# Gate tiles two per ring slot, cache pages over two queues, and layer 0's recurrence parameters begun under the first norm

**Trace summary.** The page is one execution under the profiler, slowest core; times in us unless marked ns, Lnnn a source line. Parts: engine busy times, 40 slices in busy tenths (PEclk is TensorE's granted clock), DMA queues, the critical chain, the costliest instruction groups (busy, mean ns, idle before and its releaser), DMA issues.

```text
span 2378.9 us, 29851 instructions
## 1 busy us (share of the span) xinstructions
PE 2076.4 (87%) x11240; PEld 1764.7 (74%) x11244; DVE 700.3 (29%) x1885; ACT 410.7 (17%) x823; POOL 186.3 (8%) x298
## 2 busy tenths in 40 slices
PE   7994735989999999998996449799999999999993
PEld 6783423868888888887773337688999999999982
DVE  5789450131330134012783501321000000000005
ACT  4420521021000000004214301211101101101112
POOL 1251100100002000200022000010000000000100
PEclk9996777989999999999977769799999999999995
DMA  4694212512225122513153122044576676667742
GB/s 145 137 236 150 69 47 72 201 42 68 71 78 159 60 71 74 149 59 114 67 110 89 45 79 72 20 147 149 195 251 208 213 233 219 213 218 235 243 151 84
DMA packets 107867, 311.60 MB, mean 131 GB/s; under 512 B 14592, under 2 KB 39904, under 8 KB 106560
## 3 DMA queue, kind: packets, MB, share of 16 engines
q1 hardware_dynamic: 84528, 229.00, 29.2%
q0 software_dynamic: 23248, 81.37, 12.4%
HBM read 264.22 MB, written 43.73 MB: 129 GB/s over the span
## 4 chain that ended last, share of the span: by engine, by line
PE 74%; DVE 8%; SPq 7%; issue 5%; DMA 2%; ACT 2%; POOL 0%; POOLq 0%; DVEq 0%; ACTq 0%
PE pair L677 37%; PE pair L1142 27%; PE pair L699 3%; SPq L391 2%; SPq L390 2%; DMA phase<-ssm_t 2%; PE pair L1097 1%; DVE acc L1591 1%; PE pair L827 1%; PE pair L823 1%; DVE phase L1590 1%; ACT x_res L1210 1%; SPq L389 1%; DVE kin L1561 1%; PE pair L1134 1%
## 5 line engine op out<-in xcount | busy, mean ns | idle before, releaser
L677 PE MATMUL pair<-x_res,ring 128*128 128x272 f32 (+2 forms) x2816 | 658.4, 396 | 22.5 <-ACT x_res L1210 19.7
L1142 PE MATMUL pair<-phase,ring 128*128 128x176 f32 x4224 | 635.0, 313 | 8.6 <-DVE phase L2015 7.7
L677 PEld LDWEIGHTS pair<-x_res,ring 128*128 128x128 f32 x2816 | 539.1, 192 | 136.9 <-issue 24.4
L1142 PEld LDWEIGHTS pair<-phase,ring 128*128 128x128 f32 x4224 | 631.8, 191 | 10.7 <-issue 10.6
L677 PE MATMUL pair<-phase,ring 128*128 128x272 f32 x832 | 193.8, 393 | 0.0
L677 PEld LDWEIGHTS pair<-phase,ring 128*128 128x128 f32 x832 | 158.3, 190 | 32.5 <-issue 0.4
L677 PE MATMUL pair<-acc,ring 128*128 128x272 f32 x256 | 64.3, 415 | 116.3 <-DMA ring<-w_glu_t 116.3
L2015 DVE TENSOR_TENSOR phase<-sg,pair 128x176 f32<-128x176 f32 x88 | 29.7, 338 | 437.3 <-ACT sg L1509 437.3
L677 PEld LDWEIGHTS pair<-acc,ring 128*128 128x128 f32 x256 | 51.5, 203 | 128.4 <-issue 117.1
L677 PE MATMUL pair<-cat,ring 128*128 128x272 f32 x512 | 119.6, 397 | 2.4 <-ACT cat L1435 2.4
L677 PEld LDWEIGHTS pair<-cat,ring 128*128 128x128 f32 x512 | 98.5, 193 | 23.1 <-ACT cat L1435 2.8
(11 more groups left out here) (388 smaller groups left out, 1799.0 us busy)
## 6 DMA issues: line engine op xcount, KB each, us to landing
ring<-w_gu_t SPq DMA_DIRECT2D x220, 512.0 KB, 4.0
ring<-w_dn_t SPq DMA_DIRECT2D x80, 704.0 KB, 4.2
ring<-w_in_t SPq DMA_DIRECT2D x28, 512.0 KB, 3.9
phase<-s_scratch POOLq DMA_DIRECT2D x8, 1444.0 KB, 7.5
ring<-w_ple_t SPq DMA_DIRECT2D x16, 640.0 KB, 3.9
s_scratch<-phase POOLq DMA_DIRECT2D x16, 512.0 KB, 5.8
ring<-w_out_t SPq DMA_DIRECT2D x16, 512.0 KB, 5.4
gathered_x<-phase POOLq DMA_DIRECT2D x12, 512.0 KB, 11.0
```

What stands on the lines that cost most here:

```text
L677: last = mm(pair[s][0:rows, 512 * half:512 * half + b - a], w(kc), rhs(kc)[:, a:b], start=(i == 0), stop=(i == len(kcs) - 1))
L1142: last = mm(pair[s][:, 512 * j:512 * j + CAP], w[:, 128 * kc:128 * kc + 128], src[:, kc, :], start=(kc == 0), stop=(kc == kn_ - 1))
```

**Starting point.**

| what | us |
|---|---|
| median of three runs (lowest, highest) | 2377.7 (2374.53, 2385.37) |
| the profiled execution's own time | 2380.44 |
| its span | 2378.9 |
| PE busy in the span | 2076.4 |
| DVE / ACT / POOL busy | 700.3 / 410.7 / 186.3 |

**Change tried.**

- **GLU.** Tiles of one gate and one value lie side by side in one slot: four loads of 512 KB instead of eight of 256 KB, all issued before any page. A pair of products raises `jobs_begun` once.
- **Pages.** `c_i` for sequences 4 to 7 gets its own place in PT's later half and is loaded right after `c_i` for 0 to 3, when all spills are through. After `outputs(3)` SP loads `c_k` for both halves and then `w_out`. POOL loads `c_v`, after the y it brings back from DRAM; the second half of it goes to `acc` once the first index product is done.
- **Parameters.** In layer 0 POOL loads `par` of half 1 before anything else and `par` of half 2 (in its own buffer, in `q`) soon after. ACT does `step_exp(1)`, `radius(1)`, `angle(1)` before the norm; DVE runs two steps of `params(1)` before the norm's subtraction and one, with the real part of the B powers, before its reciprocal. `params(2)` follows `params(1)` at once. PE's `b_transposes` and `kernel_taps` of both halves come between `w_in(1)` and `w_in(5)`; `spill(0, 1)` follows `spill(0, 0)`.
- **Block 2.** Its logits lie where block 1's are not, for heads of i = 0 and 1; `biased(2)` waits for `transposes(1)` at i = 2 only. `exps(1)` goes ahead of `y_evict(3)` and `mixed_out(0)`.

```diff
@@ block 2's places
+            if b == 2:
+                at = (0, 3072, 1024, 1792)[h % 4] + w * (h // 4)
@@ SP
-                for m in range(5):
-                    load(n + m, 512, io["w_glu_t"][l, GLU[m]])
+                for j in range(4):
+                    load(n + j, 1024, io["w_glu_t"][l, 2 * j:2 * j + 2].rearrange("m p c -> p m c"))
...
-                load_pages_x(l, 0, io["c_i"], pages_in[0])
+                load_pages_x(sp, l, 0, io["c_i"], pages_in[0])
+                sp.wait_ge(spill_bt, 32 * (2 * l + 2))
+                sp.wait_ge(spill_cp, 64 * (2 * l + 2))
+                sp.wait_ge(spill_e, 96 * (2 * l + 2))
+                sp.wait_ge(spill_tp, 32 * (2 * l + 2))
+                load_pages(sp, l, 1, pgI, io["c_i"], pages_in[1])
                 sp.wait_ge(core_done, 4 * l + 4)
                 sp.wait_ge(y_mm, 4 * l + 4)
-                load_pages(l, 1, pgI, io["c_i"], pages_in[1])
-                load_pages(l, 0, pgK, io["c_k"], pages_k[0])
-                load_pages(l, 0, pgV, io["c_v"], pages_v[0])
-                sp.wait_ge(si_mm, 2 * l + 2)
-                load_pages_x(l, 1, io["c_k"], pages_k[1])
-                load_pages(l, 1, pgI, io["c_v"], pages_v[1])
-                for m in range(5, 8):
-                    load(n + m, 512, io["w_glu_t"][l, GLU[m]])
+                for r in range(2):
+                    load_pages(sp, l, r, pgK[r], io["c_k"], pages_k[r])
@@ POOL
+            pool.dma_start(pars[0].rearrange("p f e -> p (f e)"), io["ssm_t"][0, 0]).then_inc(par_in, 16)
             pool.wait_ge(x_in[KC // 2 - 2], 32)
...
-            pool.dma_start(ph[:, par_at:par_at + HP * PAR_F], io["ssm_t"][0, 0]).then_inc(par_in, 16)
+            pool.wait_ge(par_in, 16)
+            pool.dma_start(pars[1].rearrange("p f e -> p (f e)"), io["ssm_t"][0, 1]).then_inc(par_in, 16)
             pool.wait_ge(f_ready, 1)
             pool.dma_start(fdram.ap(), frow[0:NH, :].unsqueeze(1).to_broadcast([NH, 128, BW])).then_inc(f_out, 16)
...
             spill(0, 0)
+            spill(0, 1)
+            pool.wait_ge(f_out, 16)
+            pool.wait_ge(spill_e, 96 * 2)
+            pool.dma_start(rbias[:, :, :], bass.AP(fdram, 127, [[BW - 1, 128], [128 * BW, NH], [1, SEQ]])).then_inc(rbias_in, 16)
...
+                load_pages(pool, l, 0, pgV, io["c_v"], pages_v[0])
+                pool.wait_ge(si_mm, 2 * l + 1)
+                load_pages_x(pool, l, 1, io["c_v"], pages_v[1])
                 pool.wait_ge(spv_ready, 2 * l + 2)
@@ PE, layer 0
                     b_transposes(1)
-                w_in(3)
+                w_in(2)
                 if l == 0:
                     pe.wait_ge(bt_ready, 1)
                     kernel_taps(1, 2)
+                w_in(3)
+                if l == 0:
+                    pe.wait_ge(kd_ready, 1)
+                    b_transposes(2)
                 w_in(4)
+                if l == 0:
+                    pe.wait_ge(bt_ready, 2)
+                    kernel_taps(2, 2)
                 w_in(5)
@@ ACT
             def step_exp(v):
-                act.wait_ge(par_in, 16 * v)
+                act.wait_ge(par_in, 16 if v == 1 else 32 * ((v + 1) // 2))
+                if v > 1:
+                    act.wait_ge(e_ready, v - 1)
+                par, pB, _ = par_of(v)
+                A(Cc, pB[:, 2:4], ACT.Copy)
...
+                exps(1)
                 y_evict(3)
                 mixed_out(0)
-                exps(1)
@@ DVE
-                powers([BP[:, k] for k in range(2)], Bb, CH)
+                powers([BP[:, k] for k in range(2)], Bb, CH, parts=(0,))
+                yield
+                powers([BP[:, k] for k in range(2)], Bb, CH, parts=(1,))
...
-            for _ in params(1):
+            early = params(1)
+            next(early)
+            next(early)
+            layer_norm(0, lambda: next(early))
...
+            for _ in early:
+                pass
+            for _ in params(2):
                 pass
...
                 choose(1)
-                if l == 0:
-                    for _ in params(2):
-                        pass
                 choose(2)
-                if l:
-                    choose(3)
+                choose(3)
                 scan(0)
                 scan(1)
-                if l == 0:
-                    choose(3)
...
+                        if b == 2 and t in (0, 2):
+                            dve.wait_ge(pt_mm, 20 * l + (2 if t == 0 else 6))
```

More of the change, by code:

```diff
@@ L163, in build @@
         SK = PAST + NS
[L164 to L169, removed]
+        wks = ph[:, pt_at + 3 * 1024:pt_at + 3 * 1024 + SK + 7]
+        pgI = ph[:, pt_at + 2 * 1024:pt_at + 4 * 1024].rearrange("p (n c) -> p n c", n=16)
+        Qzi = Lg[:, 3840:4096].rearrange("p (b a i t) -> p b a i t", b=NB, a=2, i=4)
+        wx = Lg[:, 768:896]
         rls = [sg[:, r, 0:SK] for r in range(2)]
         cut = Cut(ph)
[L172 removed]
+        pgK = [cut(16 * PAGE).rearrange("p (n c) -> p n c", n=16) for _ in range(2)]
         pgV = cut(16 * PAGE).rearrange("p (n c) -> p n c", n=16)
[L174 removed]
         pgX = acc[:, 4:8, 0:SEQ]
@@ L901, in _ @@
                     index_scores(b, 24 * l + 8 * (b - 1))
-                for i in range(6, 12):
+                for i in range(6, 13):
                     w_in(i)
-                if l == 0:
-                    pe.wait_ge(relu_ready, 24)
-                    b_transposes(2)
-                w_in(12)
-                if l == 0:
-                    pe.wait_ge(bt_ready, 2)
-                    kernel_taps(2, 2)
                 w_in(13)
@@ L959, in _ @@
                         pe.wait_ge(pt_ready, npt + 12)
-                    job(n + m, GLU_PAIR[m], 128, range(4), lambda kc: u[:, kc, :])
-                n += 8
+                    s, slot = GLU_PAIR[m], (n + m // 2) % RING
+                    begin(s)
+                    if m % 2 == 0:
+                        pe.wait_ge(w_loaded[slot], 16 * ((n + m // 2) // RING + 1))
+                    at = 512 * (1 - m % 2)
+                    product(s, lambda kc: ring[:, slot, at + 128 * kc:at + 128 * kc + 128], range(4), lambda kc: u[:, kc, :], T // 2,
+                            note=jobs_begun if m % 2 == 0 else None)
+                n += 4
                 all_empty()
@@ L1676, in params @@
                     dve.wait_ge(spill_cp, 64 * (v - 1))
-                powers([CP[:, k] for k in range(2)], [pB[:, 2], pB[:, 3]], CH + 1, negate_im=True)
+                powers([CP[:, k] for k in range(2)], [Cc[:, 0], Cc[:, 1]], CH + 1, negate_im=True)
                 V.memset(m8x[:, 0:1], 0.0).then_inc(cp_ready, 1)
@@ L1811, in _ @@
                 invert(1)
-                V.memset(Qzi, 0.0)
-                link(V.memset(wks[0:NS, SK:SK + 7], 3.0e38))
+                dve.wait_ge(pt_mm, 20 * l + 2)
+                link(V.memset(Qzi, 0.0))
                 for a in range(2):
@@ L1844, in _ @@
                 dve.wait_ge(sc_mm, l + 1)
+                V.memset(wks[0:NS, SK:SK + 7], 3.0e38)
                 V.tensor_scalar(scs[0:NS, 0:PAST], bank(7)[0:NS, :], IDX_SCALE, None, ALU.mult)
```

153 lines of the change are left out of this document (75 added, 78 removed).

**Predicted.** TensorE carries 74% of the chain of waits; only two stretches, up to each layer's sample logits, can move. 2380.4 - 45.5 (layer 0) - 74.0 (layer 1) = 2260.9, less 2.7 for the median: 2258 us, range 2210 to 2294.

**Effect.** Run time went down by 5.1%.

The changed kernel takes 2257.9 us (median of 4, 2252.6 to 2261.2) against 2379.4 for the one before on the same chip: ratio 0.949, 95% interval 0.946 to 0.952. The profiled execution took 2261.2 us, its span 2259.6, 119.3 less than before.

The account below looks back on a forecast made before the run.

Parts of the forecast that it names:

- Part 1: GLU and pages after outputs(3), worked on layer 1: sample logits start at 1340.3 instead of 1411.97, -71.7 us.
- The index wait of 9.8: Key-index pages loaded from the third search's end: PE's 9.79 us wait for them goes.
- The term for exps(1): Its eight rows on ACT, begun before outputs(3) is over, leave the path to the sample search: 4.0 us.
- Block 2's new places: First heads biased before transposes(1), beside that work: nothing more, at best 2 us.
- all eight GLU tiles are now in four slots, loaded before any page: GLU products run beside the sample search; logits follow its end by 1.9 us instead of 59.8: -57.9.
- A warmer block: Layer 1's sample block, without a long stop before it, is as warm as layer 0's: another -2.3 us.
- POOL's pages: POOL issues 32 V pages per layer at about 1.8 us each, limit 2.35: hidden, 58 us.
- rivals B and C: POOL's V pages end last: B at 2.63 us a page, 2276, chance 0.14; C at 4.5, 2396, chance 0.03.
- Part 2, the block: Layer 0 front: params(2) waits for spills behind f_scratch until 111.7; scores at 146.2, yet sample logits 45.5 us earlier.
- rival D: Layer 0: parameters land late, VectorE holds the norm up to 5 us, f_scratch with it; 2262, chance 0.05.
- the step from the transposes to the scores: PE in layer 0: 27.2 us, of which 3.0 for the clock after a stop.
- Rival A: Layer 0: no block, the BT spill doesn't wait for f_scratch; scores near 107.5, time 2219, chance 0.13.

Follow-up runs that it names:

- exps1_late: The changed kernel with exps(1) back behind y_evict(3) and mixed_out(0) on ACT; 2267.9 us, ratio 0.953.
- glu_split: The changed kernel with GLU tiles back to one per slot, five loaded early and three behind SP's K pages; 2255.0 us, ratio 0.949.
- v_on_sp: The changed kernel with the V pages loaded by SP behind the K pages instead of by POOL; 2272.5 us, ratio 0.955.
- c_strided: The changed kernel without ACT's copy of C, so VectorE reads C in the parameter tile, elements 8 words apart; 2258.7 us, one run.
- f_act: The changed kernel with f_scratch issued by ACT on its own queue instead of by POOL; 2247.4 us, ratio 0.946.
- f_wide: The changed kernel with f_scratch's same bytes written from 128 partitions instead of 8, still on POOL's queue; 2219.9 us, ratio 0.933.

**Why the prediction was right, and where it wasn't.**

**The sum of all.** -119.5 forecast and -119.3 measured is closer than its terms are, and that is luck: the way to layer 0's sample logits gained 3.6 us more than forecast and layer 1's part 1.9 more, the clock took 4.1 in layer 0's sample block, which the prediction had at nothing, and the 2.3 of a warmer block in layer 1 didn't come.

**Part 1, the sum.** -71.7 forecast, -73.6 measured in layer 1. The logits follow the search's end by 1.5 us (1.9 forecast), and the search starts 15.4 us sooner behind outputs(3) where 13.8 were forecast. The index wait of 9.8 is gone. The term for exps(1), 4.0, was too small: exps1_late puts it at 7.3 to 7.9, since the stop that it makes also lowers the clock. That is without a wait for pages behind it; before the change the two together made the 15.4. Block 2's new places weren't tried alone.

**Part 1, the cause as it was put.** The step "all eight GLU tiles are now in four slots, loaded before any page", to which 57.9 us were given, is not what makes the gain: glu_split has the three tiles behind the K pages and is as fast. There SP has 32 pages ahead of them and no longer 80, and in layer 0 the first lands 2 us before it is wanted. In v_on_sp the tiles are early and the V pages on SP, and the stop is gone as well; the 14.6 us lost there are a new wait, for the V pages themselves. So either edit removes the stop, and taken together they don't add; a kernel with both undone and only the index pages early wasn't run. The number was right because it was bounded by what is late next, the search.

**A warmer block** (-2.3) did not come: this step of the prediction failed. It took the long stop before the GLU products for what cools the sample block, and layer 0's block as the warm one. But in layer 0 that stop (58.45 us) stood before a block at full clock. What stands directly before the logits is a wait of 1.03 us there, 1.39 in layer 1 before, and 2.9 in both layers now. After the 2.9 the granted clock falls (0.68, then 0.50, 1.2 GHz), and the stretch to the value product takes 21.9 us in layer 1, 21.6 before, and 21.7 in layer 0, 17.6 before. Whether it is the length of that wait that decides wasn't tried. The rows are PE's clock in 1293.4 to 1297 and 1297.2 to 1302 (the column before the DMA share):
```profile
1293.40:1297.00 3.60, 3.60 (x14) 1.27 (x14) 0.00 (x0) 0.00 (x0) 0.00 (x0) 0.68 0.02 5
1297.20:1302.00 4.80, 4.80 (x15) 1.57 (x15) 1.66 (x4) 0.00 (x0) 0.00 (x0) 0.50 0.00 0
```

**POOL's pages.** Taken 1.8 us each; measured 1.53 in the loop and 1.41 over all 32 (45.1 us), the cost on SP too. Hidden by some 30 us; rivals B and C had the right threshold and a price that didn't occur. The rule of the Trainium skill (SBUF — State Buffer, "SBUF: two separate sides") that the prediction weighed gave 4.0 us a page; no page beside the search took that (POOL's issues took 0.54 there).

**Part 2, the block.** VectorE would reach the wait at 76 and stand until 111.7: it stood from 75.6 to 112.5. PE would stop for 46 us: 44.5. Scores at 146.2: 145.8. This is near because errors cancel. The norm slipped 4.4 us, not 1: the parameters landed at 8.4, VectorE's first steps on them ended at 16.9, and the norm's subtraction began at 16.98 instead of 14.13; the norm's second pass of matmuls behind it took 9.09 us instead of 7.60. That is rival D's mechanism, beside the block and not instead of it, and it moves: in the nine traces with that front the reciprocal starts at 27.0 to 32.7. So f_scratch went out at 54.3, not 51.3; but it took 55.4 us, not 56.3, and the spill came 2.8 us behind it, not 4.1. Against the 0.8 that is left, the step from the transposes to the scores took 25.7 us, not 27.2: only the transposes ran at the low clock (3.65 us instead of 1.91), which is 1.7 where 3.0 stood. (Four of the C steps took 1.35 us, not 2.24, but nothing waits for that, as c_strided shows.) The rest of layer 0 went as layer 1 had gone: 130.5 us to the end of outputs(3) (131.8 forecast), 67.7 to the logits (69.6). The sum came to -49.1 where -45.5 stood.

**The cause of the block.** "Those stand behind f_scratch on POOL's queue" was a part of it. f_act takes it off the queue and gets 10 us of 38; f_wide leaves it there and gets all. What blocks is the transfer's length, which comes from its 8 source partitions. Rival A's 2219 is the time of f_wide (2219.9), a kernel without the slow transfer; that they agree to 1 us is chance, since the scores start at 111.0 there and not at 107.5.

**What to carry to other kernels.**

When two edits remove the same stop, take the next thing that is late as the gain, and don't credit either edit until each has been undone alone. Before work is moved so that it waits for a transfer that nobody waited for, look at that transfer's landing: here the reordering cost 12 us with the slow one and won 17 with the fast one. A broadcast store from a few partitions, as this one, is worth spreading over all 128 when anything stands behind it. And when a long stop is removed, look at what now stands directly before the next small block: here that wait grew from 1.0 to 2.9 us in layer 0, the block ran at half the clock, and 4 us of the gain went there.

**What the hardware showed that I had not expected.**

- A store that reads few partitions again and again goes at a rate set by their number: 2.62 MB in 55.4 us from 8 (5.9 GB/s each), 29.4 from 16 (5.6 each) and 10.3 from 128 (2.0 each, so there something else is the limit). Whether the first two are a limit of each partition or of a few neighbours together is open. While it runs, its engines count as busy and others on other queues are slowed too: SP's 512 KB weight load took 23.5 us beside it and 7.6 in f_wide. By the Trainium skill (DMA: Bandwidth & Descriptors, "Issuing engines are not separate DMA queues") transfers of all issuing engines share the same 16 DMA engines; f_act's spill, landed after 32.0 us from another queue, agrees.
- VectorE's 128x1152 product takes 1.35 us with its second operand contiguous and 2.28 with elements 8 words apart.
- POOL issues a page whose address comes from a register in 1.53 us, 0.54 of it the DMA's issue, as SP does in the earlier trace rows; unrolled by four it takes 1.33 on POOL and 1.21 on SP (v_on_sp).
- After a wait of 2.9 us the clock granted to the sample block fell to 0.50 in both layers; after 1.03 us it stayed at 1.00 (layer 0 before), after 1.39 us it fell to 0.83 and then 0.50 (layer 1 before, 1412 to 1416 and 1416 to 1421).
